# Three odd output products placed in the last attention steps, two sums moved behind the first local maxima, and the local keys' product moved to other PSUM banks

### Which function is being tuned?

```python
for l in range(DEPTH):                      # DEPTH = 2: l = 0 even, l = 1 odd
    h = rms_norm(x, norm_pre[l])
    mem_n = rms_norm(mem, mem_norm[l])
    y = even_layer(h, ...) if l % 2 == 0 else odd_layer(h, ...)
    x = x + rms_norm(y, norm_post[l])

def even_layer(...):
    (c_q, c_kv, k_rope, g_mla, q_swa, k_swa, v_swa, g_swa, q_mem, g_mem) = split_cols(h @ w_in, EVEN_SPLITS)
    o_mla = mla_attention(...) * silu(g_mla)
    o_swa = banded_attention(q_swa, k_swa, v_swa, ..., SWA_WINDOW, sinks) * silu(g_swa)   # window 128
    o_mem = memory_attention(q_mem, mem_n, w_mem_kv) * silu(g_mem)
    return concatenate([o_mla, o_swa, o_mem]) @ w_out

def odd_layer(...):
    ...                                     # compressed, selected and window branches, gated; memory heads
    return concatenate([o_nsa, o_mem], axis=-1) @ w_out
```

### What does the change do?

Three places are touched.

- **Odd output.** A new job `begun` in `nsa` multiplies tiles 0, 1 and 2 of row 0 with the second half of `w_out_odd`'s columns into bank 7; `o1` then does only the first half for these three. `o1`'s row 0 now has banks 6 and 7, row 1 banks 0 and 1, and the seven products go round banks 4, 5, 2, 3, 6, 7.
- **Start of `swa`.** VectorE's setup makes two of the four pairs of right sums and the first job makes the other two. The two left sums that the first job made (`own[2]`, `own[3]`) come behind the second job, and the far and cross sums move one place on.
- **Local keys.** The last job of `p0` writes banks 4 and 5 instead of 2 and 3 and does not wait for `first_turned` to reach 2.

```diff
@@ attention_stage, product
+                        if "heads_out" in job:
+                            pe.wait_ge(out_done, job["heads_out"])
...
@@ output_by_sevens
-        row = lambda t: PS[:, 2 * t:2 * t + 2, :].rearrange("p b n -> p (b n)")
-        bank = lambda n: (4, 5, 6, 7, 0, 1)[n % 6]
+        row_banks = ((6, 7), (0, 1))
+        row = lambda t: PS[:, row_banks[t][0]:row_banks[t][1] + 1, :]
+        halves = lambda view: view.rearrange("p (b n) -> p b n", b=2)
+        bank = lambda n: (4, 5, 2, 3, 6, 7)[n % 6]
...
-                        for c in range(2):
-                            ins = nc.tensor.matmul(PS[:, 2 * t + c, :], oT[:, k, t * P:(t + 1) * P], wo(k)[:, c * HALF:(c + 1) * HALF],
+                        for c in range(1 if t == 0 and k < begun else 2):
+                            ins = nc.tensor.matmul(PS[:, row_banks[t][c], :], oT[:, k, t * P:(t + 1) * P], wo(k)[:, c * HALF:(c + 1) * HALF],
                                                    start=k == 0, stop=k == KT - 1)
...
@@ even_jobs
-    def local_keys(pe, b):
-        pe.wait_ge(first_turned, 2)
-        return project("feat", wsl[:, 0], b, None)
-    even_jobs.append((cols(we, (0, E_KSWA, P)), local_keys, copy_out(flat2(swk))))
+    even_jobs.append((cols(we, (0, E_KSWA, P)), "feat", copy_out(flat2(swk))))
     first_job = len(even_jobs) - 6
-    even_banks = lambda n: {0: 0, 1: 2, 2: 4, 3: 6, 4: 0, 5: 2}.get(n - first_job, 2 * (n % 2))
+    even_banks = lambda n: {0: 0, 1: 2, 2: 4, 3: 6, 4: 0, 5: 4}.get(n - first_job, 2 * (n % 2))
...
@@ swa
+    def near_sums(js):
+        for j in js:
+            nc.vector.tensor_tensor(right_1[:, j, :], hT_12[:, j, :], hT_11[:, j, :], ALU.subtract)
+            nc.vector.drain()
+            nc.vector.tensor_tensor(right_2[:, j, :], hT_22[:, j, :], right_1[:, j, :], ALU.subtract).then_inc(right_made, 1)
+        return nc.vector.drain()
+
     def right_sums(dve):
-        for j in range(H):
-            ...
+        near_sums(range(H // 2))
...
         if at == 0:
-            after[0] += [far_sum(0), far_sum(1)]
-            after[1] += [far_sum(2), far_sum(3)]
-            after[2] += [cross_sum(0), cross_sum(1)]
+            own = block_sums(nc.vector, left_of(3, 1), left_sums)
+
+            def first_left():
+                nc.vector.wait_ge(left_made, 1)
+                own[2]()
+                return own[3]()
+            after[0] += [first_left]
+            after[1] += [far_sum(0), far_sum(1)]
+            after[2] += [far_sum(2), far_sum(3), cross_sum(0), cross_sum(1)]
             after[3] += [cross_sum(2), cross_sum(3)]
...
-            p1["dve"], p1["dve_us"] = rest_of_first, 1.4
+            p1["dve"], p1["dve_us"] = lambda bank: near_sums(range(H // 2, H)), 2.8
...
-            p3["sums"], p7["sums"], p4["sums"] = (base,), (base, base + 1, base + 2), (base + 3, base + 4)
+            p3["sums"], p7["sums"], p4["sums"] = (base + 1,), (base + 1, base + 2, base + 3), (base + 3, base + 4)
...
@@ nsa
+    ODD_BEGUN = 3
+    out_order = [b for b in nsa_plan["bursts"] if b["last"]]
+
+    def odd_begun(bank, m):
+        nc.tensor.wait_ge(odd_out["wo_in"][m], 16 * len(odd_rows(m)))
+        return nc.tensor.matmul(PS[:, bank, :], oT[:, m, 0:P], odd_wo(m)[:, HALF:D], start=m == 0, stop=False)
+    nsa_jobs.append(dict(name="begun", role=None, i=0, c=1, mm=ODD_BEGUN, us=WIDE_US, emit=odd_begun, end_by=nsa_plan["steps"] - 1, not_before=0,
+                         heads_out=1 + max(n for n, b in enumerate(out_order) if b["k"] == 0 and b["i"] < ODD_BEGUN)))
```

More of the change, by code:

```diff
@@ L1579, in _, with output_by_sevens @@
                 copy(QB - 1)
-    def output_by_sevens(tag, post_gain, x_src, out_dst, row_runs, wo, queue, left_sums, right_sums):
+    def output_by_sevens(tag, begun, post_gain, x_src, out_dst, row_runs, wo, queue, left_sums, right_sums):
         xt_w, y_w, g_w, sq_w = carve(2 * D, 4 * D, D, D)
@@ L1665, in _ @@
                         act.drain()
-                    nc.scalar.activation(sq_w, row(t), ACT.Square, accum_out=stat[:, t:t + 1]).then_inc(sq_done, 1)
+                    nc.scalar.activation(halves(sq_w), row(t), ACT.Square, accum_out=stat[:, t:t + 1]).then_inc(sq_done, 1)
                     root(t)
@@ L1737, in _ @@
                     mean(t)
-                    scale(yt[:, t, :], row(t), t, slice(0, D)).then_inc(scaled, 1)
+                    nc.vector.scalar_tensor_tensor(out=halves(yt[:, t, :]), in0=row(t), scalar=stat[:, t:t + 1], in1=halves(g_w),
+                                                   op0=ALU.mult, op1=ALU.mult).then_inc(scaled, 1)
                     add_skip(t)
@@ L2206, in keys_in_two @@
         nc.scalar.activation(swk[HD:P, :], swk_two[HD:P, :], ACT.Copy, scale=0.0).then_inc(keys_two, 1)
-    def right_sums(dve):
-        for j in range(H):
[L2210 to L2213, removed]
+    def near_sums(js):
[4 more added lines that the diff above has]
+        return nc.vector.drain()
+    def right_sums(dve):
+        near_sums(range(H // 2))
     def swa_fill(i):
@@ L2759, in trunk @@
                     setup_pool=nsa_clear, stage_us=4.0)
-    output_by_sevens("o1", a["norm_post"][1], x1_dram, a["out"], odd_rows, odd_wo, odd_out, hT_t[:, 0:6 * SEQ],
+    output_by_sevens("o1", ODD_BEGUN, a["norm_post"][1], x1_dram, a["out"], odd_rows, odd_wo, odd_out, hT_t[:, 0:6 * SEQ],
                      (oT_t[:, 8 * SEQ:10 * SEQ], oT_t[:, 10 * SEQ:12 * SEQ], hT_t[:, 6 * SEQ:8 * SEQ], work[:, 13 * D:15 * D]))
```

### What did one profiled run look like?

The page is one execution under the profiler, slowest core; times in us unless marked ns, Lnnn a source line. Parts: engine busy times, 40 slices in busy tenths (PEclk is TensorE's granted clock), DMA queues, the critical chain, the costliest instruction groups (busy, mean ns, idle before and its releaser), DMA issues. The chain is left out here.

```text
span 1595.5 us, 21574 instructions
## 1 busy us (share of the span) xinstructions
PE 1540.3 (97%) x7420; PEld 929.9 (58%) x7420; DVE 671.3 (42%) x1897; ACT 592.8 (37%) x1592; POOL 539.7 (34%) x509
## 2 busy tenths in 40 slices
PE   7999999999899999999999999999999999999998
PEld 6665555555455555554444488567667667667443
DVE  3453445343554444453443301235345345444634
ACT  5232445353433333332221212356456456456111
POOL 0011335254533332333000100456556456546400
PEclk9999999999999999999999999999999999999999
DMA  8510310100111111134111903110010010100322
GB/s 260 130 66 3 74 24 1 24 1 1 27 28 27 27 28 27 53 109 143 53 53 43 240 27 83 37 28 15 1 41 15 2 41 15 28 15 2 132 79 79
DMA packets 110725, 82.98 MB, mean 52 GB/s; under 512 B 51424, under 2 KB 99808, under 8 KB 110208
## 3 DMA queue, kind: packets, MB, share of 16 engines
q1 hardware_dynamic: 107920, 71.82, 16.4%
q0 software_dynamic: 2384, 9.08, 2.0%
q10 hardware_dynamic: 288, 0.49, 0.1%
HBM read 68.27 MB, written 11.01 MB: 50 GB/s over the span
## 5 line engine op out<-in xcount | busy, mean ns | idle before, releaser
L1093 POOL TENSOR_SCALAR work_odd<-work_odd 128x64 f32<-128x64 f32 (+8 forms) x224 | 260.5, 1177 | 199.4 <-DVE work_odd L1165 167.4
L1093 POOL TENSOR_SCALAR work<-work 128x256 f32<-128x256 f32 (+7 forms) x160 | 197.8, 1239 | 337.6 <-DVE work L1162 337.2
L776 PE MATMUL PS<-hT,w_slots 128*128 128x512 f32 x544 | 258.8, 594 | 4.3 <-DVE queries L2505 1.8
L1144 DVE CUSTOM_DVE_ANT_0 PS<-PS,work_odd 128x64 f32<-128x64 f32 (+4 forms) x192 | 105.3, 558 | 186.4 <-PE PS L992 176.4
L1054 ACT ACTIVATE work<-PS 128x256 f32<-128x256 f32 (+3 forms) x192 | 80.5, 433 | 253.0 <-PE PS L1020 252.6
L1054 ACT ACTIVATE work_odd<-PS 128x384 f32<-128x384 f32 (+3 forms) x228 | 99.6, 462 | 175.1 <-PE PS L1020 174.2
L992 PE MATMUL PS<-keys,queries 128*128 128x512 f32 (+4 forms) x512 | 138.7, 394 | 0.0
L1063 ACT ACTIVATE work_odd<-PS,work_odd 128x64 f32<-128x64 f32 (+8 forms) x224 | 123.7, 557 | 29.7 <-DVE work_odd L1144 27.9
L776 PEld LDWEIGHTS PS<-hT,w_slots 128*128 128x128 f32 x544 | 92.7, 191 | 65.5 <-issue 64.6
L992 PEld LDWEIGHTS PS<-keys,queries 128*128 128x128 f32 x512 | 84.1, 190 | 51.3 <-issue 39.4
L1063 ACT ACTIVATE work<-PS,work 128x257 f32<-128x257 f32 (+9 forms) x160 | 91.9, 574 | 50.7 <-DVE work L1153 27.8
(11 more groups left out here) (344 smaller groups left out, 2326.1 us busy)
## 6 DMA issues: line engine op xcount, KB each, us to landing
w_slots<-w_mem_kv SPq DMA_DIRECT2D x16, 512.0 KB, 4.3
w_slots<-w_in_odd SPq DMA_DIRECT2D x13, 512.0 KB, 4.6
w_slots<-w_in_even SPq DMA_DIRECT2D x12, 512.0 KB, 4.4
work<-x SPq DMA_DIRECT2D x8, 512.0 KB, 8.8
w_slots<-w_in_even SPq DMA_DIRECT2D x16, 256.0 KB, 4.6
work<-w_out_even SPq DMA_DIRECT2D x8, 512.0 KB, 6.5
work_odd<-x SPq DMA_DIRECT2D x8, 512.0 KB, 4.3
x_scratch<-work_odd SPq DMA_DIRECT2D x8, 512.0 KB, 2.9
```

Of the source, the lines that this page charges most:

```text
L776: return nc.tensor.matmul(PS[:, bank, :], w[:, m, :], hT[:, m, cut], start=m == 0, stop=m == KT - 1)
L1093: ins = nc.gpsimd.tensor_scalar(cut, cut, coef[:, p["col"]:p["col"] + 1], None, ALU.mult)
L1144: ins = nc.vector.tensor_tensor_reduce(out=lg, in0=lg, in1=u["tr"]["bias"](p), scale=1.0, scalar=3e38, op0=ALU.add, op1=ALU.min, accum_out=mn)
```

### What were the times without the change?

| what | us |
|---|---|
| median of the timed runs | 1596.56 |
| the profiled execution's own time | 1597.32 |
| its span | 1595.5 |
| TensorE busy (97% of the span) | 1540.3 |
| VectorE busy (42%) | 671.3 |
| ScalarE busy (37%) | 592.8 |
| GpSimd busy (34%) | 539.7 |
| longest single wait of TensorE for ScalarE, at the start of `swa` | 5.0 |
| TensorE's seven waits from 1471 us to the end of `nsa`: 0.33 + 0.45 + 0.33 + 0.36 + 0.63 + 0.47 + 0.47 | 3.04 |

### What did the forecast say?

TensorE, busy for 97% of the span, was taken to bound the kernel. Keys -1.35, local attention -1.2 and odd products +1.2 us summed to -1.35 us, hence 1595.2 us, with a range of 1592.8 to 1597.6 us.

### What happened to the run time?

The edit hardly moved the run time (-0.40%).

The change makes the kernel faster: 1589.67 us (median of 6, 1589.26 to 1590.90) against 1596.52 us (median of 6, 1594.46 to 1596.62). The ratio is 0.9960, with a 95% interval of 0.9948 to 0.9971, which is 4.6 to 8.3 us less. I had forecast 1.35 us less, with a time within 0.2% of the kernel before as the likeliest outcome.

A forecast was written before the change was run, and what follows sets the result against it.

The forecast's parts named there:

- the local keys' product: End of the even input projection: starting at about 141.2 instead of 142.56 us, after the second keys' copy, saves 1.35 us.
- the start of local attention: TensorE's 4.96 us wait for the first exponentials shortens as two left sums move behind the first maximum: 1.2 us saved.
- the three odd products: 2.6 us of products moved from output block to attention block: 1.4 us hidden in waits, 1.2 us added, nothing gained.
- The first maximum: Start of local attention: it comes about 1.5 us earlier, with all four pairs of right sums still before it.
- What the sums give back: Local attention: the sums return in later places, one of them four in a row, costing an estimated 0.3 us.
- taking 2.6 us away before it only lengthens this wait: Output block: tile 4's weight load is issued at block start, so removing products ahead of TensorE's 0.72 us wait gains nothing.
- my 1.4: Attention block's last waits, 3.04 us together: they were estimated to hide 1.4 us of the three moved odd products.

### Why was the prediction wrong?

The forecast was 1.35 us less, 1595.2 us with a range of 1592.8 to 1597.6: 1.35 us from the local keys' product, 1.2 us from the start of local attention, and 1.2 us lost by the three odd products. Measured were 6.85 us less (1596.52 to 1589.67 us). Alone, the keys' move gave 2.9 us, the local part 3.5 us and the odd part 0.2 us more, none (each uncertain by about 1.5 us); their sum, 6.2 us, is the measured gain within that. The step that failed first is the price of a wait: the prediction counted both waits of TensorE that get shorter at their idle time alone and put at nothing what TensorE's clock does behind them.

**The main cause** is two waits of TensorE, of 2.03 us at the end of the even input projection and of 4.96 us at the start of local attention. The change shortens them, to 0.66 us and to 2.01 and 0.39 us, and with them go stretches in which TensorE runs at 1.2 instead of 2.4 GHz (a spell, below; it cost 1.70 us where 16 products took 15.67 instead of 13.97 us). That the waits cost time beyond their idle time was shown by leaving both as they were and letting TensorE multiply constants in them: with seven useless products more and no wait for data shorter, the kernel took 1592.86 us instead of 1595.76 us (ratio 0.9982, 0.9973 to 0.9991). The granted clock behind both waits was then 1.00, and the first cross product behind the long one took 1.02 us instead of 1.91 us. How much of it each wait gave was not measured apart. From the kernel before to the kernel after, the mean granted clock of the timed runs rose from 0.9943 to 0.9965. As an estimate, (1 - clock) x time, that is 3.5 us of the gain, uncertain by about 1 us and rather too high than too low; the rest is shorter waits.

The Trainium skill, "TensorE: Matmul & The Clock Gate", section "What's actually happening", says that the clock drops to half when the array has been idle. This case's traces agree for the 4.96 us wait (1.91 against 1.02 us behind it); behind the 2.03 us wait a spell stands in two of the five traces that hold it idle. The same section of the Trainium skill, "TensorE: Matmul & The Clock Gate", calls the number of products that run slow "run-variable". Here too it varied: behind the same 4.96 us wait the mean clock over 20 us was 0.91 in three traces and 0.83 in the fourth.

**The local keys' product, forecast 1.35 us, gave 2.9 us alone (1.4 to 4.5).** The mechanism was right: the product starts as the second keys' copy ends, and 1.36 us went between the start of the transposes ahead and its own. The term was mis-sized by what comes behind a wait: over the timed runs the mean granted clock rose from 0.9943 to 0.9954, by the same estimate 1.8 us. In the traces the stretch that holds the product takes 27.8 us with the move, and without it 29.1 us or, with a spell at half clock in it, 30.8 and 30.9 us.

**The start of local attention, forecast 1.2 us, gave 3.5 us alone (2.1 to 5.1).** The first maximum does come 1.45 us sooner, as forecast. Two things were left out. The first is the planner, the part of the program that fixes the order of TensorE's products: told 2.8 us instead of 1.4 for the first job's VectorE work, it puts a cross product (0.86 us) ahead of the unit that waits, so the wait is cut into 2.01 and 0.39 us with work between. The second is the clock: in all four traces that keep the 4.96 us wait idle the clock is low behind it, and low too behind the 3.50 us one, and in none of the two with the cut wait. With the sums moved but the planner told the old 1.4 us, the gain fell from 3.5 to 1.4 us. Within its error that difference is the clock's (0.9962 against 0.9948 over the timed runs, by the same estimate 2.2 us); the cross product inside the wait saves only 0.1 to 0.3 us by itself. In the trace the part saves 2.3 us, 3.0 us less up to the first products of the right sums' block and 0.7 us more behind; where the other 1.2 us of the 3.5 lie, one trace does not show. What the sums give back was 0.7 us and not 0.3: from there to the even output all three traces with the moved sums take 270.5 instead of 269.8 us, with more waits for GpSimd.

TensorE's waits in that stretch before:

```profile
PE PS L1020 <- POOL work L1093: 3.2, 8, 0.6
```

and after (total us, times, longest):

```profile
PE PS L1022 <- POOL work L1095: 4.0, 9, 0.8
```

**The odd products, forecast 1.2 us lost, cost nothing measurable (1596.06 us, ratio 1.0001, 0.9991 to 1.0011).** The failed step is "taking 2.6 us away before it only lengthens this wait", said of TensorE's 0.72 us wait for the weights of tile 4. It took the landing of tile 4's weights as fixed, from one trace in which it was late. Loads of the same size from the same queue took a median of 7.8 us to land there and 6.9 us in a second trace of the same kernel, with no wait at all; in that kernel with the odd part alone TensorE waited 0.26 us for tile 3 and never for tile 4. In the attention tail 2.0 of the 2.6 us were hidden (it grew by 0.6 us), more than my 1.4. With 2.6 us taken out of the output block and 0.6 us back in the tail, some 2 us should have been gained, yet rows 0 and 1 took 27.4 and 27.1 us in the two traces with the products moved, against 27.6 us in undisturbed ones without. In both, TensorE runs at half clock at the block's start (two products in 3.5 instead of 1.7 us). Among the six traces without the move one has that too, with the move both have it. Whether the move brings it about, or chance did, two traces don't settle, nor does the mean clock of the ten timed runs with the odd part alone (0.9939 against 0.9943). So this term came out near nothing with its cause in part open.

### What carries over to other kernels?

Where TensorE is busy nearly all the time, price a wait like these (2.0 and 5.0 us) as its idle time plus the slow stretch that may follow, here 1.2 to 1.7 us each and in one trace two of them, and look at the granted clock behind it before you sum up. A wait for data that can't be shortened can still be made cheaper: cut it with work that is due anyway, as the planner did with one cross product. And don't take the landing time of a load from one trace; a second trace of the same kernel moved it by about a microsecond, as much as the term at stake. Where slow stretches come and go, compare the mean granted clock of all timed runs and not that of two traces.

### What did the runs show of the hardware that was not expected?

- Keeping TensorE busy while it waited was worth 2.9 us: products of constants, read by nobody, made the kernel faster (1592.86 against 1595.76 us).
- A wait of 2.03 us was enough to be followed by half clock in two of five traces, one of 4.96 us in all four.
- Slow stretches also sit where nothing waits. All eight traces have one at 100 to 120 us, where TensorE is busy for the full 20 us (clock 0.91, twice 0.83). In all eight it begins during or right behind a group of products that use 32 of the 128 rows, here in the kernel before (`100.81 5.44 PE L1969 MATMUL PS<-consts,small 32*128 32x384 f32 x16`); whether these bring it about was not tested. Up to 410 us each of the five kernels with the 2.03 us wait left idle shows slow stretches worth two such spells, each of the three others one; in two of the five both lie at 100 to 120 us, ahead of the wait, which I can't explain. So what the 2.03 us wait itself costs beyond its idle time rests on the timed runs: the keys' move was worth 2.9 us (1.4 to 4.5), and 1.4 us of that is idle time.
- The same loads landed at different times in traces of one program: 7.8 and 6.9 us (median of four loads of 512 KB) in two traces of the kernel before, 5.9 us in that of the kernel after.
